# A dense SwiGLU whose gate and up products stream high and low activations together, in 512 columns

## The diff under test

The activations' two parts become one tensor, so that one product streams 256 columns of `act_hi` and 256 of `act_lo` past one tile of `w_hi` into one bank, in its two halves; a product of 256 columns of `act_hi` past `w_lo` is added to the first half. Each block of 128 hidden columns has a bank of its own: banks 2 and 3 for gate, 0 and 1 for up, in every group. VectorE evicts by a reduction that adds the two halves of both banks, and a second operation applies the row scale. TensorE waits for the gate eviction of the group before ahead of a gate piece, and for the product of the group before ahead of an up piece.

```diff
@@ -140,8 +140,8 @@
         res = sb("res", [P, NT, D])
         xn = sb("xn", [P, NT, D])
         gain = sb("gain", [P, D])
-        act_hi = sb("act_hi", [P, KD, S], F32R)
-        act_lo = sb("act_lo", [P, KD, S], F32R)
+        act = sb("act", [P, 2, KD, S], F32R)
+        act_hi, act_lo = act[:, 0, :, :], act[:, 1, :, :]
         cst = sb("cst", [P, C_ALL])
         rows = sb("rows", [P, 3, P])
         par = sb("par", [P, NROW + 2 * NCW])
@@ -222,7 +222,9 @@
         x_sorted = nc.dram_tensor("x_sorted", [BLOCKS * SLOTS, D], F32)
         y_sorted = nc.dram_tensor("y_sorted", [2 * E * SLOTS, D], F32)
 
-        bank = [ctx.enter_context(nc.psum_tensor(f"bank{i}", [P, 512], F32)) for i in range(8)]
+        psum = ctx.enter_context(nc.psum_tensor("psum", [P, 8, 512], F32))
+        bank = [psum[:, i, :] for i in range(8)]
+        gate_banks, up_banks = (2, 3), (0, 1)
         pair = ((bank[0], bank[1]), (bank[2], bank[3]))
 
         scr = xn[:, :, :].rearrange("p t d -> p (t d)").rearrange("p (b s) -> p b s", s=S)
@@ -1298,18 +1300,27 @@
                     def blocks(t):
                         return t[:, :].rearrange("p (b s) -> p b s", b=2)
 
+                    def both_parts(dst, banks):
+
+                        two = psum[:, banks[0]:banks[0] + 2, :].rearrange("p b (h s) -> p b s h", h=2)
+                        return nc.vector.tensor_reduce(blocks(dst), two, AX.X, ALU.add)
+
                     for j in range(NF):
                         lo_upto(q0 + ffn_piece("gate", j) + AHEAD)
                         dve.wait_ge(used, q0 + ffn_piece("gate", j) + 1)
                         if j == 0:
                             dve.wait_ge(r_all, 1)
-                        gate, up = (blocks(t) for t in pair[(j + 1) % 2])
-                        nc.vector.tensor_tensor(blocks(f_sil[j % 2]), gate, on_both, ALU.mult).then_inc(f_gate, 1)
+                        if j >= 2:
+                            dve.wait_ge(f_prod, j - 1)
+                        link(both_parts(f_sil[j % 2], gate_banks))
+                        nc.vector.tensor_tensor(blocks(f_sil[j % 2]), blocks(f_sil[j % 2]), on_both,
+                                                ALU.mult).then_inc(f_gate, 1)
                         lo_upto(q0 + ffn_piece("up", j) + AHEAD)
                         dve.wait_ge(used, q0 + ffn_piece("up", j) + 1)
                         if j >= 2:
                             dve.wait_ge(f_ahi, j - 1)
-                        link(nc.vector.tensor_tensor(blocks(f_a[j % 2]), up, on_both, ALU.mult))
+                        link(both_parts(f_a[j % 2], up_banks))
+                        link(nc.vector.tensor_tensor(blocks(f_a[j % 2]), blocks(f_a[j % 2]), on_both, ALU.mult))
                         dve.wait_ge(f_silu, j + 1)
                         ins = nc.vector.tensor_tensor(f_a[j % 2][:, :], f_a[j % 2][:, :], f_sil[j % 2][:, :], ALU.mult)
                         ins.then_inc(f_prod, 1)
@@ -1733,23 +1744,35 @@
                                 ins.then_inc(ffn_half, 1)
                         ins.then_inc(used, 1)
 
-                    gate, up = ((bank_,) for bank_ in pair[1])
+                    def parts(q, banks, ks=range(KD), bs=(0, 1), release=True):
+
+                        hi, lo = take(q, KD)
+                        for b in bs:
+                            dst = bank[banks[b]]
+                            cols = slice(b * P, (b + 1) * P)
+                            for k in ks:
+                                mm(dst.rearrange("p (h s) -> p h s", h=2), hi[:, k, cols], act[:, :, k, :],
+                                   start=k == 0, stop=False, skip_group_check=True)
+                                ins = mm(dst[:, 0:S], lo[:, k, cols], act_hi[:, k, :], start=False, stop=k == KD - 1,
+                                         skip_group_check=True)
+                        if release:
+                            ins.then_inc(used, 1)
+
                     half = (range(4), range(4, KD))
-                    columns(q0, gate, 0, KD, 2, True, True, ks=half[0], release=False)
+                    parts(q0, gate_banks, half[0], release=False)
                     norm_transpose(norm_i, (1,))
-                    columns(q0 + 1, up, 0, KD, 2, True, True, ks=half[0], bs=(0,), release=False)
+                    parts(q0 + 1, up_banks, half[0], (0,), release=False)
                     pe.wait_ge(norm_lo, 4 * (norm_i + 1))
-                    columns(q0, gate, 0, KD, 2, True, True, ks=half[1])
+                    parts(q0, gate_banks, half[1])
                     pe.wait_ge(r_diag, 1)
                     nc.tensor.matmul(bank[4][:, 0:S], ones, rstd_diag, start=True, stop=True).then_inc(r_sum, 1)
-                    columns(q0 + 1, up, 0, KD, 2, True, True, ks=half[0], bs=(1,), release=False)
-                    columns(q0 + 1, up, 0, KD, 2, True, True, ks=half[1])
+                    parts(q0 + 1, up_banks, half[0], (1,), release=False)
+                    parts(q0 + 1, up_banks, half[1])
                     for j in range(1, NF):
-                        if j >= 2:
-                            pe.wait_ge(f_prod, j - 1)
-                        gate, up = ((bank_,) for bank_ in pair[(j + 1) % 2])
-                        columns(q0 + ffn_piece("gate", j), gate, 0, KD, 2, True, True)
-                        columns(q0 + ffn_piece("up", j), up, 0, KD, 2, True, True)
+                        pe.wait_ge(f_gate, j)
+                        parts(q0 + ffn_piece("gate", j), gate_banks)
+                        pe.wait_ge(f_prod, j)
+                        parts(q0 + ffn_piece("up", j), up_banks)
                         if j == 1:
                             pe.wait_ge(r_all, 1)
                         down(j - 1)
```

## The program it belongs to

```python
def swiglu(h, w_gu, w_down):          # h (1, 256, 1024), w_gu (1024, 5632), w_down (2816, 1024)
    g, u = jnp.split(h @ w_gu, 2, axis=-1)
    return (jax.nn.silu(g) * u) @ w_down
...
h = rms_norm(x, ffn_norm_g[l])
x = x + swiglu(h, w_gu_dense[l // 2], w_down_dense[l // 2])
```

## The kernel as it stood

| | |
|---|---|
| median of 3 runs | 1596.21 us |
| lowest, highest | 1593.77, 1597.38 us |
| the profiled execution | 1595.81 us |
| its span in the trace | 1594.0 us |
| mean granted clock of TensorE | 0.983 |
| TensorE busy with products | 1521.1 us (95%) |
| VectorE, ScalarE busy | 1267.0 us (79%), 1016.6 us (64%) |

### Its profile

One profiled execution on the slowest core, in us unless ns is written; L12 is line 12 of the kernel. 1 busy time (PEld: TensorE's weight loads), 2 busy tenths in 40 slices (PEclk: granted clock), 3 DMA queues, 4 the chain that ended last, 5 costly groups with the idle time before them and its releaser, 6 DMA issues.

```text
span 1594.0 us, 21334 instructions
## 1 busy us (share of the span) xinstructions
PE 1521.1 (95%) x8019; PEld 1308.2 (82%) x8019; DVE 1267.0 (79%) x1022; ACT 1016.6 (64%) x880; POOL 66.8 (4%) x88
## 2 busy tenths in 40 slices
PE   6897999999899998999999999999999999999993
PEld 6896989999897887888888888888888888888883
DVE  5987656555669657888888888888888888888886
ACT  5344554334464646777777777777777777777774
POOL 3200013000020001000000000000000000000000
PEclk9998999999999998999999999999999999999997
DMA  9643549955443436999999999999999999999993
GB/s 348 229 159 107 171 150 324 358 175 182 159 158 106 136 116 220 383 370 376 391 371 369 395 377 365 396 372 374 391 371 376 392 368 376 393 382 361 393 386 122
DMA packets 211360, 476.06 MB, mean 299 GB/s; under 512 B 8081, under 2 KB 32834, under 8 KB 211312
## 3 DMA queue, kind: packets, MB, share of 16 engines
q1 hardware_dynamic: 203568, 448.82, 77.8%
q0 software_dynamic: 6304, 21.26, 4.1%
q10 hardware_dynamic: 1440, 5.31, 0.8%
HBM read 454.92 MB, written 20.45 MB: 298 GB/s over the span
## 4 chain that ended last, share of the span: by engine, by line
issue 61%; PE 31%; DVE 5%; ACT 1%; DMA 1%; POOL 0%; POOLq 0%; SPq 0%; DVEq 0%; ACTq 0%
PE bank L1493 6%; PE bank L1495 6%; PE bank L1494 6%; DVE z L1055 1%; PE bank L1506 1%; PE bank L1508 1%; DVE w_lo L366 1%; PE bank L1507 1%; PE bank L1729 1%; PE bank L1730 1%; PE bank L1731 1%; PE bank L1593 1%; PE bank L1665 1%; PE bank L1616 1%; PE bank L1681 1%
## 5 line engine op out<-in xcount | busy, mean ns | idle before, releaser
L366 DVE TENSOR_TENSOR w_lo<-raw,w_hi 128x2048 fp32r<-128x2048 f32 (+1 forms) x422 | 960.5, 2288 | 226.5 <-ACT w_hi L361 226.4
L361 ACT ACTIVATE w_hi<-raw 128x2048 fp32r<-128x2048 f32 (+1 forms) x422 | 806.6, 1913 | 253.9 <-PE bank L1818 104.5
L1816 PE MATMUL bank<-w_hi,xe_hi 128*128 128x512 f32 x896 | 354.8, 396 | 1.2 <-DVE w_lo L366 0.4
L1818 PE MATMUL bank<-w_hi,xe_lo 128*128 128x512 f32 x896 | 349.7, 390 | 0.0
L1817 PE MATMUL bank<-w_lo,xe_hi 128*128 128x512 f32 x896 | 349.4, 390 | 0.0
L1493 PE MATMUL bank<-act_hi,w_hi 128*128 128x256 f32 x816 | 234.6, 287 | 7.1 <-issue 4.2
L1494 PE MATMUL bank<-act_lo,w_hi 128*128 128x256 f32 x816 | 232.3, 285 | 0.0
L1495 PE MATMUL bank<-act_hi,w_lo 128*128 128x256 f32 x816 | 232.3, 285 | 0.0
L1816 PEld LDWEIGHTS bank<-w_hi,xe_hi 128*128 128x128 f32 x896 | 168.6, 188 | 37.4 <-DVE w_lo L366 4.1
L1818 PEld LDWEIGHTS bank<-w_hi,xe_lo 128*128 128x128 f32 x896 | 168.4, 188 | 36.0
L1817 PEld LDWEIGHTS bank<-w_lo,xe_hi 128*128 128x128 f32 x896 | 168.7, 188 | 33.6
(11 more groups left out here) (262 smaller groups left out, 1257.5 us busy)
## 6 DMA issues: line engine op xcount, KB each, us to landing
raw<-in_w_gu_moe_dram SPq DMA_DIRECT2D x227, 1024.0 KB, 7.4
raw<-in_w_down_moe_dram SPq DMA_DIRECT2D x112, 1024.0 KB, 7.4
raw<-in_w_gu_dense_dram SPq DMA_DIRECT2D x22, 1024.0 KB, 6.0
raw<-in_w_in_dram SPq DMA_DIRECT2D x16, 1024.0 KB, 8.4
raw<-in_w_down_dense_dram SPq DMA_DIRECT2D x11, 1024.0 KB, 5.4
x_sorted<-stat POOLq DMA_DIRECT2D x17, 512.0 KB, 12.2
raw<-in_w_mem_kv_dram SPq DMA_DIRECT2D x8, 1024.0 KB, 6.6
raw<-in_w_out_dram SPq DMA_DIRECT2D x8, 1024.0 KB, 4.9
```

The source lines that it names most:

```text
L361: nc.scalar.activation(w_hi[q % SPLIT][:, 0:n], raw[q % RAW][:, 0:n], ACT.Copy).then_inc(hi_done, 1)
L366: nc.vector.tensor_tensor(w_lo[q % SPLIT][:, 0:n], raw[q % RAW][:, 0:n], w_hi[q % SPLIT][:, 0:n].bitcast(F32), ALU.subtract).then_inc(lo_d ...
L1816: mm(dst, xe_hi[:, kk, :], hi[:, k, :], start=kk == 0, stop=False)
L1818: ins = mm(dst, xe_lo[:, kk, :], hi[:, k, :], start=False, stop=kk == KD - 1)
```

## Timing with the edit

New time over old: 1.0025, so close to no change.

| | before | after |
|---|---|---|
| median (lowest to highest), us | 1596.12 (1593.77 to 1598.03) | 1600.37 (1597.41 to 1603.26) |
| ratio to before, 95% interval | | 1.0025 (1.0016 to 1.0034) |
| profiled execution's span, us | 1594.0 | 1597.9 |
| TensorE, VectorE busy, us | 1521.1, 1267.0 | 1518.7, 1292.4 |
| products issued by TensorE | 8019 | 7667 |

A forecast was written before the change was run, and what follows sets the result against it. TensorE was taken to bound the dense stage. Added waits of 5.8 us, less 4.0 us from 20 shorter pieces and 0.6 us the kernel before lost itself, gave +1.2 us: 1597.4 us, range 1593.5 to 1602.0.

The forecast's parts named there:

- The reduction takes about 1.23 us: VectorE's evictions in the dense stage: a reduction over 1024 elements about 1.23 us; each eviction grows by 1.27 us.
- The chain's period grows from 13.72 to 16.26 us, just under TensorE's: Splits, evictions, silu and product on VectorE and ScalarE: 16.26 us a period against TensorE's 16.58, so hardly catching up.
- The second gate piece starts 1.7 us later, then come waits of 1.9, 0.4 and 1.8 us: 5.8 in all: TensorE at the dense stage's start: waits for the first eviction, the product and two splits, 5.8 us in all.
- A pair of products takes 0.3475 us, a piece 5.56, the period 16.58: TensorE's gate and up pieces: 16 pairs of 512- and 256-column products, 5.56 us instead of 5.76; period 16.58 instead of 16.98.
- The kernel before loses 0.6 us in its second and third group, which goes: Dense stage's start: the kernel before reached 283.21 instead of 282.62 us; this 0.6 us was taken off the added waits.
- Nothing was counted behind the last gate eviction but the 0.2 us saved in the last up piece: End of the dense stage: no added cost forecast; each of 20 pieces counted as saving 0.20 us.
- a reduction of 1.6 us: Slower case: strided reduction across two banks, chain 17.0 us a period, outlasting TensorE, about 1602 us; chance of slower 0.33.

The follow-up runs named there:

- half of each bank evicted: The changed kernel with its reductions taken away: each eviction is one operation reading only the first half of each bank, high x low term left out; 1598.51 us, ratio 1.0009.

## Afterwards

### Why the time rose by 4 us where 1 was forecast

The main cause is the reduction that adds the two halves of the banks. Each takes 1.22 us, and makes an eviction 1.95 us long instead of 0.69. In the first three groups of the kernel before, VectorE and ScalarE already work without a pause for TensorE, and there most of what is added to their chain becomes a wait of TensorE: the six reductions in these groups, with their chained waits, add about 7.6 us to the chain and lengthened the stage by 4.46 us. With all reductions taken away (and one term of the sum left out) the stage took 187.72 us instead of 193.07; with the reductions alone put on the kernel before, with its old products and two sets of banks, it took 194.78 us instead of 188.93. With reductions only from the fourth group on it took 188.61 us. These are lengths of the stage; the whole times (1598.51, 1605.11 and 1597.54 us; 1596.12 before and 1600.37 changed) go the same way, but move by some 3 us with the clock granted outside the stage.

Point by point, as the prediction had it:

- *The reduction takes about 1.23 us.* Right: 1.22 us. The Trainium skill, page "VectorE: DVE Perf Modes", section "The TRN2 errata — SBUF-src ops pay a fixed extra latency per instruction", gives (N + 151) / 0.96 ns for a float32 `tensor_tensor` addition of N elements; from that, 1.224 us is an estimate for 1024 elements. The trace's 1.22 us agrees with it, though the reduction is another operation and reads PSUM.
- *The chain's period grows from 13.72 to 16.26 us, just under TensorE's.* Right: 16.24 us, from the second gate eviction (256.84 us) to the sixth (321.80). TensorE's period was longer than forecast, so the chain, said to be hardly able to catch up, had caught up by the seventh eviction (338.42 us).
- *The second gate piece starts 1.7 us later, then come waits of 1.9, 0.4 and 1.8 us: 5.8 in all.* Right but for tenths: the piece started at 244.79 us instead of 242.90, 1.89 us later, and the waits were 1.47, 0.18 and 1.59 us, 5.13 in all. The second gate piece's own wait grew from 0.3 to 2.2 us. Less of this is due to the one set of banks than the order of waits suggests: with cheap evictions only 1.0 and 0.2 us of waits stayed.
- *A pair of products takes 0.3475 us, a piece 5.56, the period 16.58.* This is the term that was mis-sized. The prediction added the spacing of 512-column products in a row (0.2275 us) and of 256-column ones in a row (0.120 us). In turns a pair took 0.353 us and a piece 5.65; the down piece took 5.50 us instead of 5.47, and the period was 16.79 us: a saving of 0.19 us a period where 0.40 was counted. So TensorE won back 0.75 us over the last four periods (the seventh gate eviction came 338.42 - 334.15 = 4.27 us later than before, the eleventh 405.59 - 402.07 = 3.52 us), where 1.6 were counted. With the eight products of 512 columns issued first and the eight of 256 after them, the stage was 1.29 us shorter. Why turns cost more stays open; in the third group of the same kernel four pairs in turns took 0.345 us each.
- *The kernel before loses 0.6 us in its second and third group, which goes.* By the starts of its gate pieces it loses 277.26 - 242.90 - 2 x 16.98 = 0.40 us; the other 0.2 us lie between the last product of a piece and its eviction, in every group, and stay. The changed kernel loses more than that beside its waits: from 244.79 to 282.20 it took 37.41 us, of which two periods and three waits make 36.82, so 0.6 us of its own, whose cause stays open. By the fourth gate piece TensorE was later by 282.20 - 277.26 = 4.94 us, 0.18 of that from ahead of the stage, so 4.8 us where 5.8 - 0.6 - 4 x 0.20 = 4.4 were counted.
- *Nothing was counted behind the last gate eviction but the 0.2 us saved in the last up piece.* There the longer chain costs 0.80 us: the first addition of the output stands behind two splits of later weights, which the last evictions delay (16.25 us from the last gate eviction to that addition, 15.45 before). With reductions in the last eight groups only, the same stretch took 16.25 us, and 15.37 with none: that is nearly all of the 0.89 us by which these two stages differ.

The sum with what was measured: 4.8 us by the fourth gate piece, less 1.4 us from there to the last gate eviction, plus 0.8 us behind it, is 4.2 us; the stage's length rose by 4.14. The prediction had 4.4 - 3.0 - 0.2 = 1.2. Of the 2.9 us between the two, 2.0 are the savings up to the last gate eviction (3.8 counted, 1.8 found) and 1.0 lies behind it; the rest nearly cancels.

The way was right, and so was the mechanism: a chain on VectorE and ScalarE that makes TensorE wait in the second and third group. The size was not: the likeliest value, 1.2 us more, was a third of the measured rise. That 1600.37 us still lies in the range of 1593.5 to 1602.0 is partly luck. Its upper end was set for a reduction of 1.6 us, and the reduction took 1.22.

### What to carry to other kernels

A saving on the busiest engine is paid out only where that engine sets the pace; first find the stretches in which the other engines do (here the first three groups, where evictions follow the steps before them with no wait for TensorE), and price there what the change adds (here 4.5 us of the 7.6 us added came through), with the tail behind the last group. A delay of the engine that sets the pace is carried to the end of the stage, less what its own saving wins back, here 0.19 us a group. Spacings of products are taken from rows of the same pattern: here sizes in turns took more than the sum of sizes in a row. And where some stretches run at half clock, compare the length of the changed stage as well as the whole time.

### What the runs showed of the hardware

Products of 512 and 256 columns in turns took 0.353 us a pair over most of the stage (0.345 us in the third group, with the same order and the same granted clock of 1.00); in groups of eight they took 0.349 us; each size with nothing but its own kind around it 0.2275 + 0.120 = 0.3475 us. The Trainium skill, page "TensorE: Matmul & The Clock Gate", section "Back-to-back issue gap", gives N / 2.4 + 2.5 ns for an isolated gap at full clock, 216 ns for 512 columns and, as an estimate from the formula, 109 ns for 256. The products here, each with a weight load of its own, come 11 to 12 ns later than that, in the kernel before too.

Two kernels with a shorter dense stage than the changed kernel's did not keep the gain, and their later stages ran at a lower clock: in the changed kernel with the first group as before, the windows 480 to 540 us and 600 to 640 us had granted clocks of 0.94 and 0.83 where the changed kernel had 0.97 and 0.87. With reductions from the fourth group on only, the stage was 4.5 us shorter and the rest only 0.9 us longer, so a shorter stage need not bring this. In slices of 5 us TensorE goes down to 0.50 in these stretches (610 to 620 us in the kernel with half of each bank evicted, after a slice in which it was busy for 2.3 of 5 us), which is 1.2 GHz of its 2.4; in the mixture of experts behind it was busy for 60.0 of 60 us, and the clock was 1.00. The same kernel has both outcomes: with half of each bank evicted the executions with a mean clock of 0.982 took 1595.46 to 1595.77 us, near the 1595.2 us that had been expected of it, and those with 0.978 or 0.979 took 1598.14 to 1600.13 us. What decides between them was not tried.
